# Strip blocks of an attention phase: one unit of eight heads instead of two of four

**Profile.** The page is one execution under the profiler, slowest core; times in us unless marked ns, Lnnn a source line. Parts: engine busy times, 40 slices in busy tenths (PEclk is TensorE's granted clock), DMA queues, the critical chain, the costliest instruction groups (busy, mean ns, idle before and its releaser), DMA issues. The chain is left out here.

```text
span 3276.2 us, 52175 instructions
## 1 busy us (share of the span) xinstructions
PE 3153.0 (96%) x19180; PEld 2748.2 (84%) x19180; DVE 1691.6 (52%) x3635; ACT 1401.0 (43%) x2948; POOL 731.9 (22%) x752
## 2 busy tenths in 40 slices
PE   8999999997999998999599999999999999999996
PEld 5888888886777777888489999999999999999996
DVE  5545545554677774555554444344444344444455
ACT  5333333333788883333333333333333333333443
POOL 0111111113311451222122202222102222112432
PEclk9999999999999999999699999999999999999998
DMA  6222122125744545555347666777666677667895
GB/s 221 54 59 55 46 60 54 48 59 160 229 120 117 159 112 160 192 196 182 106 145 174 151 145 163 169 168 168 144 154 167 164 168 166 136 157 168 230 281 203
DMA packets 389121, 476.13 MB, mean 145 GB/s; under 512 B 131905, under 2 KB 268865, under 8 KB 388801
## 3 DMA queue, kind: packets, MB, share of 16 engines
q1 hardware_dynamic: 368192, 404.35, 46.1%
q0 software_dynamic: 20736, 69.22, 8.5%
HBM read 361.44 MB, written 112.00 MB: 145 GB/s over the span
## 5 line engine op out<-in xcount | busy, mean ns | idle before, releaser
L2200 DVE TENSOR_TENSOR exp_lo<-exp_stage,exp_hi 128x2048 fp32r<-128x2048 f32 x192 | 440.2, 2293 | 565.5 <-ACT exp_hi L1763 565.5
L1763 ACT ACTIVATE exp_hi<-exp_stage 128x2048 fp32r<-128x2048 f32 x192 | 366.3, 1909 | 13.9 <-DMA exp_stage<-in_w_up 5.4
L2477 PE MATMUL exp_ps_g<-exp_xT_hi,exp_lo 128*128 128x384 f32 x1024 | 343.6, 336 | 10.0 <-DVE exp_lo L2200 8.8
L2477 PE MATMUL exp_ps_g<-exp_xT_hi,exp_hi 128*128 128x384 f32 x1024 | 343.2, 335 | 0.0
L2477 PE MATMUL exp_ps_g<-exp_xT_lo,exp_hi 128*128 128x384 f32 x1024 | 343.1, 335 | 0.0
L2477 PE MATMUL exp_ps_u<-exp_xT_hi,exp_lo 128*128 128x384 f32 x1024 | 342.3, 334 | 0.0
L2477 PE MATMUL exp_ps_u<-exp_xT_hi,exp_hi 128*128 128x384 f32 x1024 | 342.0, 334 | 0.0
L2477 PE MATMUL exp_ps_u<-exp_xT_lo,exp_hi 128*128 128x384 f32 x1024 | 342.0, 334 | 0.0
L2007 POOL DMA_INDIRECT scratch_y<-exp_area,route_slots x45 | 92.3, 2051 | 936.0 <-issue 900.6
L1295 ACT ACTIVATE att_prob<-att_prob,att_o 128x256 f32<-128x256 f32 (+1 forms) x576 | 265.7, 464 | 81.1 <-DVE att_o L1344 77.9
L1959 POOL DMA_INDIRECT exp_xe<-scratch_xn,exp_rows_of x180 | 214.4, 1191 | 103.6 <-issue 54.5
(11 more groups left out here) (354 smaller groups left out, 7213.5 us busy)
## 6 DMA issues: line engine op xcount, KB each, us to landing
exp_stage<-in_w_gate SPq DMA_DIRECT2D x256, 256.0 KB, 5.3
exp_stage<-in_w_up SPq DMA_DIRECT2D x256, 256.0 KB, 5.4
exp_stage<-in_w_down SPq DMA_DIRECT2D x256, 256.0 KB, 3.9
out_qT<-scratch_o SPq DMA_DIRECT2D x72, 264.0 KB, 3.0
first_v<-scratch_v SPq DMA_DIRECT2D x64, 256.0 KB, 3.9
scratch_xn<-mix_xn SPq DMA_DIRECT2D x24, 544.0 KB, 3.3
memory_x<-in_x SPq DMA_DIRECT2D x24, 512.0 KB, 3.4
first_v<-scratch_v SPq DMA_DIRECT2D x192, 64.0 KB, 2.2
```

The lines of the kernel that those rows point to most:

```text
L1763: self.nc.scalar.activation(self.hi[:, m % self.RW, :, :], self.stage[:, m % self.RS, :, :], ACT.Copy).then_inc(self.hi_sb, 1)
L2200: nc.vector.tensor_tensor(w_lo[:, m % RW, :, :], stage[:, m % RS, :, :], w_hi[:, m % RW, :, :].bitcast(F32), ALU.subtract).then_inc(s["w_l ...
L2477: x_ = nc.tensor.matmul(ps[:, f, 0:S], a[:, m % RW, k, f * P:(f + 1) * P], b[:, k, :], start=(n == 0), stop=(n == 3 * KC - 1))
```

**Starting point.**

- time, median of 3 runs: 3267.76 us (3265.8 to 3270.42)
- span of the profiled execution: 3276.2 us
- PE busy: 3153.0 us (96%)
- DVE busy: 1691.6 us (52%)
- ACT busy: 1401.0 us (43%)
- first mask to last exponential of the attention phase: 794.2 to 1237.4 us
- PE / DVE / ACT busy from 1055 to 1090 us, strips of the long sequence: 33.42 / 26.01 / 32.10 of 35.00 us
- PE / DVE / ACT busy from 890 to 990 us, wide strips: 94.81 / 68.45 / 78.26 of 100.00 us

**Computes.**

```python
DILATED_PATTERNS = ((128, 1), (512, 4), (2048, 16))
def dilated_attention(q, k, v):
    for window, dil in DILATED_PATTERNS:
        radius = window // (2 * dil)
        ...
        o, lse = banded_attention(by_residue(q), by_residue(k), by_residue(v), radius)
    ...
    w = jax.nn.softmax(jnp.stack(lses), axis=0)
    return jnp.einsum('pbsh,pbshd->bshd', w, jnp.stack(outs))
# banded_attention, per block of 128 queries:
#   scores = q k * dh**-0.5, masked to the band; m = max; p = exp(scores - m); den = sum(p); o = p v / den
```

**Modification.** A block of one chunk becomes one unit that holds all eight heads; a block of two chunks stays two units of four heads. A unit thus always has 256 columns in each place of the score and probability buffers: two heads' strips of 128 side by side, or one head's of 256. The pipeline has 120 units instead of 144. Waits that counted two units per block now look the last unit of the block up (ENDS), and the join begins 13 and 9 units before the end instead of 20 and 13. The order of the blocks, the buffers and AHEAD stay as they are.

```diff
+    def pairs(self, half):
+        return range(2 * half, 2 * half + 2) if self.chunks == 2 else range(4)
+    def group(self, half, jj):
+        return [(i, j) for i, j in enumerate(self.pairs(half)) if self.slot(i) == jj]
+    def slot(self, i):
+        return i if self.chunks == 2 else i // 2
+    def place(self, i):
+        return slice(0, 2 * P) if self.chunks == 2 else slice(i % 2 * P, (i % 2 + 1) * P)
...
-    NU = 2 * NB
+    UNITS = [(c, g) for c, b in enumerate(blocks) for g in range(b.chunks)]
+    NU = len(UNITS)
+    ENDS = [max(n for n, (of, _) in enumerate(UNITS) if of == c) + 1 for c in range(NB)]
...
-        T0, T1 = NU - 20, NU - 13
+        T0, T1 = NU - 13, NU - 9
...
                 def turn(n, jj):
...
-                        for k in range(b.chunks):
-                            x_ = nc.tensor.transpose(ps_p[:, jj, b.chunks * f + k, :], prob[:, n % RP, jj, f, k * P:(k + 1) * P], ident[:])
+                        for k in range(2):
+                            x_ = nc.tensor.transpose(ps_p[:, jj, 2 * f + k, :], prob[:, n % RP, jj, f, k * P:(k + 1) * P], ident[:])
...
                 def exps(n, jj):
...
+                    for i, j in b.group(half, jj):
+                        for f in range(2):
+                            h = D_A + 2 * j + f
+                            p = prob[:, n % RP, jj, f, b.place(i)]
...
-                    nc.scalar.activation(probT[:, 0, 0:2 * b.chunks, :], ps_p[:, 0, 0:2 * b.chunks, :], ACT.Copy).then_inc(pT_a, 1)
+                    nc.scalar.activation(probT[:, 0, :, :], ps_p[:, 0, :, :], ACT.Copy).then_inc(pT_a, 1)
...
                 def mask(n):
-                    c, half = n // 2, n % 2
+                    c, half = UNITS[n]
                     b = blocks[c]
                     dve.wait_ge(scored, n + 1)
                     ge(dve, pT_ps, 2 * (n - RP + 1))
                     if half == 0 and c >= RO:
                         dve.wait_ge(o_stored[c % RO], o_count[c - RO])
...
                     for jj in range(2):
-                        for f in range(2):
+                        for i, j in b.group(half, jj):
+                            for f in range(2):
...
                 for n in range(NU):
                     out_p(n)
-                    if n % 2 and n > 1:
-                        out_o(n // 2 - 1)
+                    if n - 1 in ENDS:
+                        out_o(ENDS.index(n - 1))
                     if n + AHEAD < NU:
                         mask(n + AHEAD)
```

More of the change, by code:

```diff
@@ L1137, in load_v @@
                 def load_v(c):
-                    ge(sp, pv_ps, 4 * (c - RV + 1))
+                    if c >= RV:
+                        sp.wait_ge(pv_ps, 2 * ENDS[c - RV])
                     first.load_v(sp, A, c)
@@ L1195, in _ @@
                         done += 1
-                    ge(pool, scored, 2 * (c - RQ + 1))
+                    if c >= RQ:
+                        pool.wait_ge(scored, ENDS[c - RQ])
                     nc.gpsimd.tensor_copy(*gathered(c)).then_inc(q_set, 1)
@@ L1199, in _ @@
                     if n == 0:
-                        pool.wait_ge(scored, 2 * LEFT)
+                        pool.wait_ge(scored, ENDS[LEFT - 1])
                         pool.wait_ge(w_loaded, 16)
@@ L1228, in scores @@
                         seen[0] = need
-                    if n == 2 * LEFT:
+                    if c == LEFT and half == 0:
                         pe.wait_ge(padded, 4)
@@ L1233, in scores @@
                     ge(pe, masked, 2 * (n - 1))
-                    for jj in range(2):
+                    for i, j in enumerate(b.pairs(half)):
                         for f in range(2):
-                            j = 2 * half + jj
-                            x_ = nc.tensor.matmul(ps_s[:, n % 2, f, jj, 0:b.W], q[f * HD:(f + 1) * HD, c % RQ, j, :], b.keys(kP, f, j),
+                            x_ = nc.tensor.matmul(ps_s[:, n % 2, f, b.slot(i), b.place(i)], q[f * HD:(f + 1) * HD, c % RQ, j, :], b.keys(kP, f, j),
                                                   start=True, stop=True)
@@ L1241, in turn @@
                 def turn(n, jj):
-                    b = blocks[n // 2]
                     pe.wait_ge(p_sb, 2 * n + jj + 1)
@@ L1256, in values @@
                         ge(pe, o_sb, c - 1)
-                    for k in range(b.chunks):
+                    for k in range(2):
+                        j, chunk = (2 * half + jj, k) if b.chunks == 2 else (2 * jj + k, 0)
                         for f in range(2):
-                            j = 2 * half + jj
                             x_ = nc.tensor.matmul(ps_o[f * HD:(f + 1) * HD, c % 2, j * P:(j + 1) * P],
-                                                  v[:, c % RV, k, (2 * j + f) * HD:(2 * j + f + 1) * HD],
-                                                  probT[:, jj, b.chunks * f + k, :], start=(k == 0), stop=(k == b.chunks - 1))
+                                                  v[:, c % RV, chunk, (2 * j + f) * HD:(2 * j + f + 1) * HD],
+                                                  probT[:, jj, 2 * f + k, :], start=(chunk == 0), stop=(chunk == b.chunks - 1))
                     x_.then_inc(pv_ps, 1)
@@ L1277, in _ @@
                     turn(n, 1)
-                    if n % 2 and n > 1:
-                        back(n // 2 - 1)
+                    if n - 1 in ENDS:
+                        back(ENDS.index(n - 1))
                     if n + AHEAD < NU:
@@ L1283, in _ @@
                     values(n, 1)
-                back(NB - 1)
+                for c in range(NB):
+                    if ENDS[c] >= NU - 1:
+                        back(c)
             @block.scalar
@@ L1288, in exps @@
                 def exps(n, jj):
-                    c, half = n // 2, n % 2
+                    c, half = UNITS[n]
                     b = blocks[c]
                     act.wait_ge(masked, 2 * n + jj + 1)
-                    for f in range(2):
[L1293 to L1296, removed]
+                    for i, j in b.group(half, jj):
+                        for f in range(2):
+                            h = D_A + 2 * j + f
+                            p = prob[:, n % RP, jj, f, b.place(i)]
+                            x_ = nc.scalar.activation(p, p, ACT.Exp, bias=o[:, c % RO, h:h + 1], scale=-1.0,
+                                                      accum_out=o[:, c % RO, HA + h:HA + h + 1])
                     x_.then_inc(p_sb, 1)
                 def out_oT(c):
-                    act.wait_ge(pv_ps, 4 * (c + 1))
+                    act.wait_ge(pv_ps, 2 * ENDS[c])
                     ge(act, back_ps, c - 1)
@@ L1314, in _ @@
                     out_p(n)
-                    if n % 2 == 0 and n:
-                        out_oT(n // 2 - 1)
+                    if n in ENDS:
+                        out_oT(ENDS.index(n))
                     if n + 1 < NU:
@@ L1341, in mask @@
                     for jj in range(2):
[L1342 to L1346, removed]
+                        for i, j in b.group(half, jj):
+                            for f in range(2):
+                                h = D_A + 2 * j + f
+                                x_ = nc.vector.tensor_tensor_reduce(
+                                    out=prob[:, n % RP, jj, f, b.place(i)], in0=ps_s[:, n % 2, f, jj, b.place(i)], in1=masks[:, b.mask, 0:b.W],
+                                    scale=-1.0, scalar=3e38, op0=ALU.add, op1=ALU.min, accum_out=o[:, c % RO, h:h + 1])
                         x_.then_inc(masked, 1)
                 def out_p(n):
-                    b = blocks[n // 2]
                     dve.wait_ge(pT_ps, 2 * n + 2)
                     ge(dve, pv_ps, 2 * n)
-                    nc.vector.tensor_copy(probT[:, 1, 0:2 * b.chunks, :], ps_p[:, 1, 0:2 * b.chunks, :]).then_inc(pT_b, 1)
+                    nc.vector.tensor_copy(probT[:, 1, :, :], ps_p[:, 1, :, :]).then_inc(pT_b, 1)
                 def out_o(c):
@@ L1380, in _ @@
                             join.mean(dve, t)
-                out_o(NB - 1)
+                for c in range(NB):
+                    if ENDS[c] >= NU - 1:
+                        out_o(c)
 def mix_phase(nc, A, affinity, w, early, join, table, stored):
```

**After the run.** The edit cost 0.77% of the run time.

The kernel after takes 3297.28 us (median of 4 runs, 3292.64 to 3298.08) against 3269.09 us (3265.8 to 3271.18): a ratio of 1.0077, 95% interval 1.0065 to 1.009, so 21 to 29 us slower. In two later comparisons the kernel before took 3272.2 us.

What follows compares the result with a forecast made beforehand. VectorE's serial loop through the store was to bound the strips, about 5.3 us a block against 4.57; about 12 us (long sequence) plus 10 (short) less about 2 made 20 us more: 3288 us, range 3276 to 3298.

Steps and rivals of the forecast that it cites:

- serial loop: VectorE in the strips: probT copy 0.69, output copy 0.69, store's landing 2.1, eight masks 1.7: 5.2 us, about 5.3 with handovers.
- The stalled rounds: Some 19 mask rounds in the strips stall: fourteen in the long sequence, about 12 us; five in the short, estimated 10 us.
- its two causes: Short sequence's strips: two stores per block, issued one after the other, and the join of the first two token tiles on VectorE.
- the blocks without a stall give back about 2 us: Blocks outside the some 19 stalled mask rounds were to gain about 2 us; what follows is only shifted.
- The strongest other side: Strips: stores land unseen, ScalarE's 4.1 to 4.3 us sets the pace, 24 blocks gain up to 0.45 each: 3257 us; faster 0.08.
- the median landing: Store of a strip block's output: its landing was entered in VectorE's loop at 2.1 us.

**Why the prediction was right, and where it fell short.**

**The main cause.** With one unit per block, the mask of block c and the copy of output c-4 fall into the same round of VectorE, and the mask may not write the buffer until the store of that output has landed. In the strips of the long sequence each such round holds about 2.4 us of waiting for a store (29.0 us in 12 rounds), and a strip block (128 keys) takes 5.3 to 5.65 us instead of 4.57 (the first of the 13 rounds 6.31). A fifth output buffer, which takes these waits away, brings the changed kernel from 3297.28 to 3259.28 us, below the 3272.26 us that the kernel before took beside it; in the profiles the kernel saves 35 us behind block 13 (counted from 0) and some 4 us ahead of it, before the strips. Under the old units the same buffer leaves the strips at 4.57 us a block, so it is the new units that need it.

**The round.** The forecast was a serial loop of two copies, the store's landing and eight masks, 5.2 to 5.3 us; the trace shows just this sequence, at 5.30 us in its shortest rounds and 5.5 us on average over 13. It was right because it followed the buffer and not the busy times. The wait stood in the code before, unchanged, and cost the strips nothing then, because three units lay between copy and mask. Storing each output in two halves put about 0.8 us on the usual wait and on the round.

**The stalled rounds.** About 12 us were forecast for the long sequence and 10 us for the short one; measured are 12.2 us in 13 rounds and 10.2 us in 5. The 10 us were an estimate without a working, so its size is in part luck; its two causes were named rightly. With the join of the three patterns moved into the wide blocks the five rounds shrank from 35.3 to 31.3 us, 4.1 us less unrounded; the 6.2 us that they kept above the 25.1 before go with the two stores to a block.

**The step that failed: "the blocks without a stall give back about 2 us".** This was the last term of the forecast sum, for everything outside the stalled rounds, and that part cost time instead. The sum was 20 us, and the measured loss is 25 us by the ratio of 1.0077 (28 us between the medians) and 25.3 us in the trace; the stalled rounds account for 22.4, so the rest is 3 us to the bad and not 2 to the good. It lies at the changes from wide blocks to strips. In the short sequence blocks 60 to 64 take 27.5 us instead of 24.9; they take 27.5 us with a fifth output buffer too, so no store causes it, and 26.7 us with the join moved away. In the long sequence, where no join runs, the last wide block takes 7.43 us instead of 5.25, again with five buffers as well; there the way back to wide blocks returns 1.7 us. So the change costs about 2 us without a store and without the join. That the longer units themselves cost it is a reading, not shown: no run took them apart.

**The strongest other side.** The forecast named one rival: if the stores landed unseen, ScalarE's own 4.1 to 4.3 us per block would set the pace, for 3257 us. With five output buffers just this came about: 4.04 us per block, ScalarE busy for 40.00 of 40 us, 3259.28 us. The gain was there, 8.7 us between old and new units with five buffers each; with four buffers the waits took 38 us.

**The range.** 3276 to 3298 us held the 3297.28 by 0.7 us, and that it held is in part luck. The forecast took the median landing for each round. Some stores landed about 2 us later: in the profile of the kernel after no strip of the long sequence waited so long, in that of the same strips with the join moved three did. The first took 3292.64 us, the second 3299.97. Whether the other timed runs of the kernel after had such rounds is not known.

**What to carry to other kernels.**

When units of a pipeline are merged, count every buffer's depth again in time: a ring of four blocks, with the masks two units ahead, left three units between copy and next writer while a block was two units, and leaves none when a block is one. The waits to look for are those that show nothing in the trace of before because they were met long ago; the place where copy, store and next writer stand in one engine's order tells whether the merged kernel closes a loop through a DMA. One more buffer was worth more there, 38 us, than the merge gained, 8.7 us. Moving the copy of the output one step earlier might do the same; it was not tried.

**What the runs showed of the hardware.**

Single stores of 264 KB landed 4.1 to 4.3 us after issue where the median in the same stretch was 2.1. In the execution of the kernel after with the join begun earlier, one was issued at 1032.01 us. A load of values (256 KB), issued 0.4 us behind it, was late as well: 4.3 us to its landing, against 2.6 for the next one. This is the rate of all DMA traffic, both together, from 1033.9 to 1036.4 us, in 40 slices of 62.5 ns:

```profile
GB/s 197 164 229 229 360 197 295 197 197 230 131 164 98 67 0 0 34 0 0 34 0 34 34 34 0 34 33 33 0 33 33 33 33 0 33 33 0 0 0 0
```

Nearly everything is through after 14 slices, at 1034.8; then a thin stream of about 33 GB/s or nothing goes on until about 1036.1, when the store counts as landed. Whether that stream is the store's or the load's does not show in it, and what held it back was not tried. In a loop that waits for every store such a straggler costs its full 2 us (rounds of 7.2 and 7.4 us instead of 5.3 to 5.6). With five buffers one store of 4.3 us, issued at 1073.01 us, held VectorE up nowhere; it was the last of the strips, so for a store among them this is not shown.
